# One block of an attention and MLP network on eight cores: three score buffers of two banks, passes in sequence on two output banks, and weight loads of the last stage paced

## The diff under test

The score buffers `psS` become three of two banks each; `psM` and one `psO` bank go. TensorE's scores run three pairs ahead in place of two, and a fourth `PT` buffer lies in unused room of `band`. Passes are no longer interleaved: they follow one another and use the two `psO` banks in turn, and a `band`, `trb` or `fin` writes to the bank that the running pass doesn't hold, after that bank's evacuation and before the next pass takes it. The near pairs of `sel` stand together between two halves of its far ones. The placing rule of the works changes with it. At the end, `wuo` is loaded in four quarters while the last pass runs, in place of one load in the last stage; `W1m` is loaded in eight parts, each after a count of projections, in place of two at once; and the load of the second activation block goes ahead of that of the attention outputs.

```diff
@@ -103,35 +94,24 @@
         for j in range(NOWN):
             for g in range(2):
                 sel = self.run("sel", j, g, self.ch[j].nkt)
-                near = [pair for pair in sel if not pair.far]
-                beside = sum(local.get((j + 1, g), []), [])
-                self.pairs += spread(sel[0:4 * j], beside + near)
-        self.banks()
+                self.pairs += sum(local.get((j + 1, g), []), [])
+                self.pairs += sel[0:2 * j] + sel[4 * j:] + sel[2 * j:4 * j]
+        for q, pair in enumerate(self.pairs):
+            ps = pair.ps
+            pair.start = ps.p0 is None
+            if pair.start:
+                ps.p0, ps.last, ps.no = q, q + ps.npair - 1, len(self.passes)
+                self.passes.append(ps)
+            pair.stop = ps.last == q
+        for c in range(4):
+            last = self.by["sel", NOWN - 1, 1]
+            self.quarter_free.append(max(q for q, pair in enumerate(self.pairs) if pair.ps is last and pair.pi // 16 == c))
...
@@ -182,7 +162,9 @@
             credit -= self.COST[w.kind]
             if w.kind in ("band", "trb", "fin"):
                 last_pe = q
-                w.no, nm = nm, nm + 1
+                w.no, w.beside, nm = nm, self.pairs[q].ps, nm + 1
+                if w.beside.no + 1 < len(self.passes):
+                    self.passes[w.beside.no + 1].works_before = nm
...
-            biased = q + 2 < len(self.pairs) and not self.pairs[q + 2].far and ps.j > 2
+            room = ps.last - q >= (0 if ps.j < 4 else 2)
             while todo and (credit > 0 or end):
-                can = [w for w in todo if ready(w) and (w.kind not in ("band", "trb", "fin") or (not biased and last_pe + 1 <= q) or end)]
+                can = [w for w in todo if ready(w) and (w.kind not in ("band", "trb", "fin") or (room and last_pe + (1 if ps.j < 3 else 2) <= q) or end)]
...
-            late = self.ended[ps.no - NOT + 1] if pair.stop and ps.no >= NOT - 1 else None
+            late = self.passes[ps.no - NOT + 1] if pair.stop and ps.no >= NOT - 1 else None
...
-                assert at["trb", ps.j, ps.g] + 3 <= ps.p0
+                assert at["trb", ps.j, ps.g] + 4 <= ps.p0, (ps.j, ps.g)
...
-            PT = [sbD(f"PT{i}", [128, 1024], BF16) for i in range(3)]
+            PT = [sbD(f"PT{i}", [128, 1024], BF16)[:] for i in range(3)] + [band[:, 4:8, :].rearrange("p i n -> p (i n)")]
...
-            psS = [psD(f"psS{i}", [128, 2, 512]) for i in range(2)]
-            psO = [psD(f"psO{i}") for i in range(3)]
-            psM = psD("psM")
-            trb = psM[:].bitcast(BF16).rearrange("p (m c) -> p m c", m=8)
+            psS = [psD(f"psS{i}", [128, 2, 512]) for i in range(3)]
+            psO = [psD(f"psO{i}") for i in range(2)]
...
+
+                def wuo_load(c):
+                    SP.dma_start(out=KTf[:, S + 4096 * c:S + 4096 * c + 4096].rearrange("p (r n) -> p r n", r=4),
+                                 in_=wuo_d.ap()[:, 4 * c:4 * c + 4]).then_inc(wuo_in, 16)
 
...
+                    if ps is plan.by["sel", NOWN - 1, 1]:
+                        if pair.start:
+                            SP.wait_ge(wuo_cast, 16 * 16)
+                        for c in range(4):
+                            if plan.quarter_free[c] == plan.pairs.index(pair):
+                                SP.wait_ge(s_done, plan.quarter_free[c] + 1)
+                                wuo_load(c)
...
+                SP.wait_ge(wuo_in, 64)
...
+
+            def beside(w):
+                return psO[(w.beside.no + 1) % 2]
+
+            def turned(w):
+                return beside(w)[:].bitcast(BF16).rearrange("p (m c) -> p m c", m=8)
...
-                return PT[q % 3][:, 0:512 * pair.width]
+                return PT[q % 4][:, 0:512 * pair.width]
...
-                    if q >= 3:
-                        ACT.wait_ge(o_done, q - 2)
-                    ACT.activation(probs(q), psS[q % 2][:, 0:pair.width, :].rearrange("p a c -> p (a c)"),
+                    if q >= 4:
+                        ACT.wait_ge(o_done, q - 3)
+                    ACT.activation(probs(q), psS[q % 3][:, 0:pair.width, :].rearrange("p a c -> p (a c)"),
                                    AF.Exp).then_inc(exp_done, 1)
...
-                    if q >= 2:
-                        PE.wait_ge(exp_done, q - 1)
+                    if q >= 3:
+                        PE.wait_ge(exp_done, q - 2)
...
-                    if pair.start and ps.before:
-                        PE.wait_ge(evacuated, ps.before.no + 1)
+                    if pair.start and ps.no >= 2:
+                        PE.wait_ge(evacuated, ps.no - 1)
+                    if pair.start and ps.works_before:
...
+                scores(2)
                 for q, pair in enumerate(plan.pairs):
-                    if q + 2 < len(plan.pairs):
-                        scores(q + 2)
+                    if q + 3 < len(plan.pairs):
+                        scores(q + 3)
                     values(q)
                     for w in pair.then:
+                        if w.beside and w.beside.no:
+                            PE.wait_ge(evacuated, w.beside.no)
...
-                                    mm = PE.matmul(psM[:, c0:c0 + n], pc, sums[:, min(i, 1), 0:n],
+                                    mm = PE.matmul(beside(w)[:, c0:c0 + n], pc, sums[:, min(i, 1), 0:n],
...
+                u_load(1)
                 o_load(0)
-                u_load(1)
...
             def pool():
-                POOL.wait_ge(wuo_cast, 16 * 16)
-                POOL.dma_start(out=KTf[:, S:2 * S].rearrange("p (r n) -> p r n", r=16), in_=wuo_d.ap()).then_inc(wuo_in, 16)
-                POOL.wait_ge(wuo_in, 16)
                 POOL.wait_ge(w1_cast, 32 * 16)
-                for q in range(2):
-                    POOL.dma_start(out=W1m[:, 4 * q:4 * q + 4, :], in_=w1_d.ap()[:, 4 * q:4 * q + 4, :]).then_inc(w1m_in, 16)
+                for kc in range(8):
+                    POOL.wait_ge(up_mm, 6 * kc + 2)
+                    POOL.dma_start(out=W1m[:, kc, :], in_=w1_d.ap()[:, kc, :]).then_inc(w1m_in, 16)
...
-                PE.wait_ge(wuo_in, 16)
+                PE.wait_ge(wuo_in, 64)
...
-                PE.wait_ge(w1m_in, 32)
+                PE.wait_ge(w1m_in, 128)
```

More of the change, by code:

```diff
@@ L55, in __init__ @@
         self.npair = (n + 1) // 2
-        self.p0 = self.last = self.bank = self.before = self.no = None
+        self.p0 = self.last = self.no = None
+        self.works_before = 0
     def width(self, pi):
@@ L77, in __init__ @@
         self.kind, self.ps, self.j, self.g, self.half = kind, ps, j, g, half
[L78 to L88, removed]
+        self.no = self.beside = None
 class AttnPlan:
@@ L97, in __init__ @@
         self.ch = [Chunk(j) for j in range(NOWN)]
-        self.by, self.passes, self.pairs = {}, [], []
+        self.by, self.passes, self.pairs, self.quarter_free = {}, [], [], []
         local = {(k, g): [self.run("cmp", k, g, self.ch[k].nct), self.run("win", k, g, 5), self.run("swa", k, g, 2)]
@@ L115, in run @@
         return [Pair(ps, pi) for pi in range(ps.npair)]
[L117 to L134, removed]
     def order_work(self):
@@ L313, in build @@
         wg_cast, wuo_cast, w1_cast, w2_cast = sem("wg_cast"), sem("wuo_cast"), sem("w1_cast"), sem("w2_cast")
-        wg_in, tab_cast, uE0_in = sem("wg_in"), sem("tab_cast"), sem("uE0_in")
+        wg_in, wuo_in, tab_cast, uE0_in = sem("wg_in"), sem("wuo_in"), sem("tab_cast"), sem("uE0_in")
         stage_end = sem("stage_end")
@@ L1075, in scores @@
                             bias = BA[:, i, g, :]
-                        mm = PE.matmul(psS[q % 2][:, h2, :], lhsT, rhs, start=True, stop=not biased)
+                        mm = PE.matmul(psS[q % 3][:, h2, :], lhsT, rhs, start=True, stop=not biased)
                         if biased:
-                            mm = PE.matmul(psS[q % 2][:, h2, :], ident[:], bias, start=False, stop=True)
+                            mm = PE.matmul(psS[q % 3][:, h2, :], ident[:], bias, start=False, stop=True)
                     mm.then_inc(s_done, 1)
@@ L1084, in values @@
                     p, g = ps.j % 2, ps.g
-                    if pair.start and ps.before:
-                        PE.wait_ge(evacuated, ps.before.no + 1)
+                    if pair.start and ps.no >= 2:
+                        PE.wait_ge(evacuated, ps.no - 1)
+                    if pair.start and ps.works_before:
+                        PE.wait_ge(m_free, ps.works_before)
                     PE.wait_ge(exp_done, q + 1)
@@ L1092, in values @@
                         for h in range(4):
-                            mm = PE.matmul(psO[ps.bank][:, 65 * h:65 * h + 65], pr[:, h2 * 512 + 128 * h:h2 * 512 + 128 * h + 128], v,
+                            mm = PE.matmul(psO[ps.no % 2][:, 65 * h:65 * h + 65], pr[:, h2 * 512 + 128 * h:h2 * 512 + 128 * h + 128], v,
                                            start=(pair.start and h2 == 0 and h == 0), stop=(pair.stop and h2 == pair.width - 1 and h == 3))
```

(23 more changed lines are left out.)

## The program it belongs to

```python
def masked_softmax(s, mask):
    s = jnp.where(mask, s.astype(jnp.float32), -jnp.inf)
...
    e = jnp.exp(s - m)
    return e / jnp.maximum(jnp.sum(e, axis=-1, keepdims=True), 1e-30)
...
    def chunk(args):
...
        pc = masked_softmax(sc, cmp_end[None, :] <= t[:, None])
        oc = jnp.einsum('bgrqn,bngd->bqgrd', pc.astype(vc.dtype), vc)
...
        _, idx = lax.top_k(score, topk)
...
        p_s = masked_softmax(ss.reshape(b, g, r, NSA_QBLOCK, n_keys), mask_s)
        o_s = jnp.einsum('bgrqn,bgqnd->bqgrd', p_s.astype(vg.dtype), vg.reshape(b, g, NSA_QBLOCK, n_keys, d))
...
        p_w = masked_softmax(sw, mask_w)
        o_w = jnp.einsum('bgrqk,bkgd->bqgrd', p_w.astype(vwc.dtype), vwc)
        gs = jax.nn.sigmoid(gc.astype(jnp.float32)).astype(qc.dtype)
        return gs[..., 0:1] * oc + gs[..., 1:2] * o_s + gs[..., 2:3] * o_w
...
        y = jax.nn.sigmoid(gate_a) * (o_a @ w_up_nsa[l]) + jax.nn.sigmoid(gate_b) * (o_b @ w_up_swa[l])
        h = h + rms_norm(y @ w_out[l], norm_mix_post[l])
        u = rms_norm(h, norm_mlp_pre[l])
        f = jnp.square(jax.nn.relu(u @ w_mlp_in[l])) @ w_mlp_out[l]
        h = h + rms_norm(f, norm_mlp_post[l])
```

## Where the time went without the edit

| what | value |
|---|---|
| median of three runs | 2676.4 us (2673.24 to 2681.03) |
| the profiled execution, its time | 2683.28 us |
| its span, slowest core | 2681.7 us (cores: 2667.4 to 2681.7) |
| PE busy | 2391.8 us (89%) |
| ACT busy | 1693.6 us (63%) |
| DVE busy | 900.8 us (34%) |
| chain that ended last | PE 57%, ACT 25%, issue 7%, DMA 5%, DVE 4% |

### Profiler output for the unedited kernel

The page is one execution under the profiler, slowest core; times in us unless marked ns, Lnnn a source line. Parts: engine busy times, 40 slices in busy tenths (PEclk is TensorE's granted clock), DMA queues, the critical chain, the costliest instruction groups (busy, mean ns, idle before and its releaser), DMA issues.

```text
span 2681.7 us, 63580 instructions; the slowest of 8 cores (2667.4 to 2681.7 us)
## 1 busy us (share of the span) xinstructions
PE 2391.8 (89%) x23856; PEld 1609.4 (60%) x23856; DVE 900.8 (34%) x2191; ACT 1693.6 (63%) x1892; POOL 135.4 (5%) x242
## 2 busy tenths in 40 slices
PE   6999999888888888888888888888779979999998
PEld 3555554345555555555555555555568868888887
DVE  4777672056333322231221111120015542332222
ACT  4554441167888889999999998999724433332232
POOL 0000002500000000000000000000000000000000
PEclk9999999999999999999999999999989999999999
DMA  8899978822222221222221222111173352111100
GB/s 225 249 257 251 258 215 195 157 57 57 43 44 41 38 41 26 44 39 29 42 42 27 39 30 30 21 21 64 44 229 95 111 180 87 37 44 49 33 17 33
DMA packets 164741, 237.56 MB, mean 89 GB/s; under 512 B 63680, under 2 KB 137536, under 8 KB 155072
## 3 DMA queue, kind: packets, MB, share of 16 engines
q1 hardware_dynamic: 134096, 169.46, 22.0%
q0 software_dynamic: 30208, 63.86, 13.9%
q10 hardware_dynamic: 144, 0.16, 0.0%
HBM read 222.78 MB, written 73.20 MB: 110 GB/s over the span
## 4 chain that ended last, share of the span: by engine, by line
PE 57%; ACT 25%; issue 7%; DMA 5%; DVE 4%; ACTq 1%; POOL 1%; SPq 0%; DVEq 0%; POOLq 0%
ACT PT L1028 23%; PE psS L1076 10%; PE pG L1464 6%; PE pZ L1487 4%; PE pU L1487 4%; PE psS L1078 4%; PE pG L1378 4%; PE p_v L655 3%; PE pU L1464 3%; PE psO L1093 2%; DMA xq<-xb 2%; PE pZ L1403 2%; PE p_vcn L626 2%; PE p_st L606 2%; PE p_ks L626 2%
## 5 line engine op out<-in xcount | busy, mean ns | idle before, releaser
L1028 ACT ACTIVATE PT<-psS 128x1024 bf16<-128x1024 f32 (+1 forms) x1216 | 1168.8, 1010 | 129.5 <-PE psS L1078 87.6
L1076 PE MATMUL psS<-QA,KT 127*128 127x512 bf16 (+1 forms) x2176 | 666.8, 378 | 144.7 <-ACT PT L1028 105.1
L1093 PEld LDWEIGHTS psO<-VAf,PT 128*128 128x128 bf16 x8704 | 410.0, 97 | 261.3 <-issue 7.4
L1093 PE MATMUL psO<-VAf,PT 128*128 128x65 bf16 x8704 | 442.7, 193 | 0.7 <-ACT PT L1028 0.6
L1212 DVE COPY OT<-psO 128x260 f32<-128x260 f32 x128 | 54.8, 428 | 860.8 <-PE psO L1093 857.4
L1076 PEld LDWEIGHTS psS<-QA,KT 127*128 127x128 bf16 (+1 forms) x2176 | 148.4, 96 | 237.5 <-issue 219.9
L553 DVE SCALAR_TENSOR_TENSOR uTw<-xq,gn,rs 128x512 bf16<-128x512 f32 x256 | 172.5, 745 | 115.6 <-ACT rs L518 115.6
L509 ACT ACTIVATE WQ<-xq 128x2048 bf16<-128x2048 f32 x64 | 121.0, 1910 | 74.8 <-DMA xq<-xb 74.8
L1653 DVE TENSOR_TENSOR GH<-yT 128x512 bf16<-128x512 bf16 x128 | 54.3, 424 | 316.5 <-ACT yT L1569 316.5
L1464 PE MATMUL pG<-u,W1m 128*128 128x256 bf16 x1376 | 158.5, 273 | 0.0
L1078 PE MATMUL psS<-uTw,ident 128*128 128x512 bf16 x384 | 146.4, 381 | 0.0
(11 more groups left out here) (222 smaller groups left out, 2893.2 us busy)
## 6 DMA issues: line engine op xcount, KB each, us to landing
xq<-xb SPq DMA_DIRECT2D x64, 1024.0 KB, 9.0
w_d<-w_m POOLq DMA_DIRECT2D x64, 256.0 KB, 4.1
xoE<-xT_own SPq DMA_DIRECT2D x8, 1024.0 KB, 6.9
W1m<-w_d POOLq DMA_DIRECT2D x2, 4096.0 KB, 25.7
ht_d<-xoE SPq DMA_DIRECT2D x8, 1024.0 KB, 7.4
KT<-w_d POOLq DMA_DIRECT2D x2, 4096.0 KB, 16.0
QA<-qn_d SPq DMA_DIRECT2D x88, 64.0 KB, 3.0
xoE<-ht_d SPq DMA_DIRECT2D x5, 1024.0 KB, 6.2
```

The lines of the kernel that those rows point to most:

```text
L1028: ACT.activation(probs(q), psS[q % 2][:, 0:pair.width, :].rearrange("p a c -> p (a c)"), AF.Exp).then_inc(exp_done, 1)
L1076: mm = PE.matmul(psS[q % 2][:, h2, :], lhsT, rhs, start=True, stop=not biased)
L1093: mm = PE.matmul(psO[ps.bank][:, 65 * h:65 * h + 65], pr[:, h2 * 512 + 128 * h:h2 * 512 + 128 * h + 128], v, start=(pair.start and h2 == 0 ...
```

## Measured

The kernel now needs 2.6% less time.

The changed kernel takes 2607.4 us against 2676.0 us (medians; ratio 0.9736, 95% interval 0.9713 to 0.9759). That is 70 us less (2.6% of 2676.0), and 2595 us with a range of 2565 to 2640 us was forecast. In some executions the cores of one die are granted a lower clock and take longer: the medians of all kernels here include them, the ratios, their intervals and the 70 us do not, and of the profiled executions only that of the kernel whose `W1m` loads are not paced is such a one, so the end of its last stage is read on cores 2 to 5 alone, which were not disturbed there.

A forecast was written before the change was run, and what follows sets the result against it. The prediction took ScalarE to bound the attention stage, and waits for activations and a low clock to delay the last stage's start. It summed 2676 - 62 - 19 to about 2595 us, range 2565 to 2640 us.

The forecast's parts named there:

- 62 us from the attention: Attention stage: of 105 us that ScalarE lost waiting for scores, 62 us were counted as gained.
- Biased pairs hidden by the third buffer: Attention: with three score buffers the next scores have two exps, so the 0.46 us missing per biased pair fits.
- The fed rate of ScalarE: Attention: four exps fed without a gap take 3.93 us, 0.98 us each, against TensorE's 0.79 us per unbiased pair.
- The late chunks lose nearly all of their idle time: Attention, late chunks: ScalarE's idle time was expected to go nearly entirely; no separate size given.
- its rival: Pass ends: TensorE stands until VectorE empties a bank, 0.8 us at about 128, adding 102 us: about 2697 us; slower 0.06.
- The early chunks keep their idle time: Attention, early chunks: with few unbiased pairs to catch up in, they keep their idle time; no separate size given.
- The start of the last stage: Last stage's start: early wuo and paced W1m loads remove activation waits and low-clock stretch, 7.1 + 9.0 + 1.6 + 1.7 = 19 us.

## Afterwards

### Why the prediction was right, and in which steps it was not

The main cause of the 70 us is the third score buffer. With everything else of the change in place and two score buffers in place of three, the kernel took 2684.3 us, ratio to the kernel before 1.0003 (0.9978 to 1.0028), and the attention stage 1394.2 us in place of 1319.0 (1376.7 before). So the buffer is worth 75 us in the attention, and the new order of the passes by itself costs 17.5 us. The weight loads alone brought 11 us (ratio 0.9958, 0.9946 to 0.9971). No run has the third buffer in the old order, where `psM` and a third `psO` bank take its place; what it would bring there is open.

**The forecast of 2595 us was a sum of 62 us from the attention and 19 us from the start of the last stage.** Measured by stretch: 57.7 us (1376.7 less 1319.0), 19.5 us, and 5.1 us given back later. The 62 us were a share of 105 us of ScalarE's waits that no line of the forecast works out, and the 57.7 us are a net of parts that it didn't have, so that they lie close together is in part luck.

**Biased pairs hidden by the third buffer: right.** The step was that scores with a bias, which came 0.46 us late, would fit into two exps. ScalarE's waits for them fell from 78.3 us in 172 waits to 20.0 us in 34. To size it in the chunks from 7 on (core 2), take for each exp the time from the end of the one before to its own end, less 0.917 us (0.489 for one of half width). For `win`, `swa`, `cmp` and the near pairs of `sel` this excess fell from 80.7 to 14.8 us. With the third buffer taken out of the changed kernel it was 65.4 us, so most of this is the buffer's and not the order's. Four near pairs in a row did not exhaust the buffers: their part fell from 34.5 to 3.5 us.

**The fed rate of ScalarE: missed.** The forecast took 3.93 us for four exps, 0.98 us each, as what ScalarE does without a gap. One exp alone does last 1.02 us, but started in time it overlaps the one before, and the step is 0.917 us. With two buffers about every second exp of an unbiased stretch lost that overlap, in steps of 0.92 and 1.00 us that no row of ScalarE's waits shows. In the far pairs of the chunks from 7 on (core 2), 311 exps with steps of 0.96 to 1.08 us had cost 24.8 us; the changed kernel has 4 of them, 0.3 us. With two buffers put back, 352 and 28.0 us were there again. The Trainium skill, page "ScalarE: Activation LUTs", section "What ACT_TABLE_LOAD costs", says that back-to-back ACTIVATEs overlap by about 93 ns; this trace agrees, with 1.02 - 0.917 = 0.10 us.

**"The late chunks lose nearly all of their idle time": missed.** In the far pairs, single gaps (steps over 1.08 us) grew from 27.3 to 57.2 us. The excess of all exps in these chunks, biased pairs and short passes with them, went from 132.9 to 72.0 us, not to nearly nothing: 65.9 us and 24.5 us won, 29.9 us lost. The forecast named the loss in its rival (TensorE stands at a pass end until VectorE has emptied a bank), at 0.8 us for each of 128 pass ends. It is another size at another place: about 2.0 us, at the second `band` of a chunk and group (`band` sums the exps of the compressed keys for the selection). There the pass in front, `swa`, is a single pair, and VectorE has the normalization of `win` (1.8 us) ahead of the evacuation. Between 700 and 1700 us TensorE stood 48.7 us in 27 waits for an evacuation before a `band`, part of which the buffers covered, and in the chunks from 7 on its clock was down to 1.2 GHz for 30.7 us (before: 5.1 us): a stretch at that clock began within 1.5 us of 61 of the 128 stops of the eight cores there. With these normalizations held back until the next `sel` pass, 4.2 us in 5 waits were left, the clock was down for 6.8 us, the attention took 1281.5 us and the whole 2571.0 us, ratio 0.9589 (0.9573 to 0.9605). So the change left 39 us lying that a new order of VectorE's work brings, though TensorE then waited longer before other works (38.5 us in place of 19.2 before `trb` and `fin`, core 2).

**The early chunks keep their idle time: right, and not for the reason given.** Chunks 0 to 6 took 353.6 us before and 356.2 us after. The reason given was that they have too few unbiased pairs to catch up in. But the third buffer wins there, too: without it these chunks took 364.9 us. What it wins, 8.7 us, is less than the 11.3 us that the rest of the change costs. With the normalizations held back they took 340.9 us, so 15 us lay in the same order of VectorE's work. TensorE's clock was down to 1.2 GHz for 37.4 us of these chunks (6.4 before, 16.8 with the normalizations held back).

**The start of the last stage: the size right, a cost behind it left out.** 19 us were forecast and 19.5 us came. Without the pacing of `W1m` that stretch took 65.5 us, so 12.8 us of it are the pacing's and the remaining 6.7 us belong to the early `wuo` and the order of the loads. The forecast charged nothing for the paced loads, which run on beside the work that follows: on core 2 TensorE waited 2.8 us for activations (`KC`) and 1.8 us for attention outputs (`oE`) there, which the kernel before didn't, and from the first matmul of the output projection on the kernel took 686.7 us in place of 681.6. Without the pacing, it took 682.3 to 683.6 us on four cores. That term should have been 19 less 5.

### What to carry to other kernels

Read an engine's fed rate from the distance between two ends, never from the duration of one row or a run of merged rows: here an exp started in time overlapped its predecessor, and with one buffer too few that overlap was lost in steps that no list of ScalarE's waits showed. When a bank is shared by turns, the engine that empties it must reach the evacuation first: look at what stands ahead of it in that engine's order at the shortest pass, and move work that nobody waits for behind it. Then look who waits next, as more than half of the stop came back here before other works. A large load that is paced stopped holding up the small ones at once (12.8 us), but met others later (about 5 us); count both ends.

### What the runs showed of the hardware that had not been expected

An engine busy 35% of the span held up TensorE: 27 waits for VectorE of 1.8 us each on average, and a granted clock of 0.97 to 0.98 between 900 and 1700 us, where the kernel before had 0.98 to 1.00. After a stop of 2.01 us the two score matmuls of a pair took 1.01 us in place of 0.59. Not each such stop was followed by the lower clock: in the chunks from 7 on, over all cores, 61 of 128 stops of 2.0 us were, and none of 120 stops of 1.0 us in the kernel with two score buffers.

A deeper lookahead made the stop longer: with two score buffers the wait before a `band` took 24.0 us in 24, and no stretch in the late chunks was at 1.2 GHz; with three, it took 48.7 us in 27. TensorE, running further ahead, arrives about 1 us earlier at the bank that VectorE has yet to empty.
